# Two heads' 64x64 output tiles in one PSUM bank, taken out by one copy

### Which function is being tuned?

```python
def rwkv7_scan(r, w, k, v, kk, b):
    def step(state, inp):
        r_t, w_t, k_t, v_t, kk_t, b_t = inp
        sa = jnp.einsum('bhvk,bhk->bhv', state, kk_t)
        state = (state * w_t[:, :, None, :] - sa[..., None] * b_t[:, :, None, :]
                 + v_t[..., None] * k_t[:, :, None, :])
        return state, jnp.einsum('bhvk,bhk->bhv', state, r_t)
...
    o = rwkv7_scan(r_h, w_h, k_h, v_h, kk, kk * a_h)
    mean = jnp.mean(o, axis=-1, keepdims=True)
    var = jnp.mean(jnp.square(o - mean), axis=-1, keepdims=True)
    o = ((o - mean) * lax.rsqrt(var + RWKV_GN_EPS)).reshape(bsz, T, D_A) * lnx_w + lnx_b
```

### What does the change do?

Both heads' output tiles are written to one bank, head 0 to its partitions 0 to 63 and head 1 to its partitions 64 to 127, where they were written to the same partitions of two banks. One semaphore event is sent after the last matmul, where each head had its own, and one copy of 128x512 stands where two of 64x512 stood. The counts of both semaphores in a pass fall from 2 to 1. The matmuls, their order and their operands stay.

```diff
-                 m0=1, c1=8, rh=8, c2=8, u=8, c3=8, st=8, ot=2, o=2, m1=1, oc=1, osq=1, m2=1, vl=1, vr=1, y=2, mx=1)
+                 m0=1, c1=8, rh=8, c2=8, u=8, c3=8, st=8, ot=1, o=1, m1=1, oc=1, osq=1, m2=1, vl=1, vr=1, y=2, mx=1)
...
-                                ins = pe.matmul(bank[1 + g][r, i * CR:(i + 1) * CR], lhs, rhs_, start=term == 0, stop=term == 2)
-                                if i == NCH - 1 and term == 2:
-                                    ins.then_inc(S["ot"], 1)
-                    W(pe, "o", 2)
+                                ins = pe.matmul(bank[1][r, i * CR:(i + 1) * CR], lhs, rhs_, start=term == 0, stop=term == 2)
+                    ins.then_inc(S["ot"], 1)
+                    W(pe, "o", 1)
                     pe.matmul(bank[6][:], self.con("ones64"), o, start=True, stop=True).then_inc(S["m1"], 1)
...
-                    for g in range(2):
-                        W(dve, "ot", g + 1)
-                        dve.tensor_copy(o[g * CR:(g + 1) * CR, :], bank[1 + g][g * CR:(g + 1) * CR, :]).then_inc(S["o"], 1)
+                    W(dve, "ot", 1)
+                    dve.tensor_copy(o, bank[1][:]).then_inc(S["o"], 1)
```

### What did one profiled run look like?

How to read it: one execution, slowest core, us unless ns; L and a number is a source line. 1 busy time by engine, 2 the same in 40 slices (tenths; PEclk the granted TensorE clock), 3 DMA queues, 4 the chain that set the end, 5 groups by cost and what they waited for, 6 DMA issues and landing times. The chain is left out here.

```text
span 1655.3 us, 16763 instructions
## 1 busy us (share of the span) xinstructions
PE 1416.0 (86%) x6161; PEld 873.9 (53%) x6161; DVE 572.3 (35%) x1020; ACT 441.9 (27%) x728; POOL 108.2 (7%) x158
## 2 busy tenths in 40 slices
PE   5996978969785999999999997699859999999960
PEld 3444747556474554857648566345535454454520
DVE  3237254261721004454364553221341111211217
ACT  4154343242331014425244243011201111111102
POOL 0000000000000001001010010000011222222110
PEclk9997989989886999999999998799959999999985
DMA  5100010000001101000010000560038999898907
GB/s 201 47 0 1 1 40 0 0 0 0 1 1 46 45 1 38 1 26 13 2 36 0 0 0 1 203 208 39 26 120 297 321 335 315 312 323 312 328 28 314
DMA packets 114248, 164.72 MB, mean 100 GB/s; under 512 B 12086, under 2 KB 97436, under 8 KB 108956
## 3 DMA queue, kind: packets, MB, share of 16 engines
q1 hardware_dynamic: 104988, 147.33, 25.6%
q0 software_dynamic: 9216, 16.80, 2.7%
HBM read 155.71 MB, written 25.17 MB: 109 GB/s over the span
## 5 line engine op out<-in xcount | busy, mean ns | idle before, releaser
L675 PE MATMUL bank<-hT_or_x,gdn_w 128*128 128x512 f32 x384 | 175.4, 594 | 2.1 <-ACT gdn_raw L574 2.1
L1377 PE MATMUL bank<-rt_w_out,mixT 128*128 128x512 f32 x256 | 114.3, 607 | 5.5 <-DMA rt_w_out<-w_out 5.5
L1672 PE MATMUL bank<-w_gate_up_early,ex_xt 128*128 128x512 f32 x256 | 115.6, 605 | 1.8 <-DVE ex_xt L1774 1.8
L1672 PE MATMUL bank<-mixT,ex_xt 128*128 128x512 f32 x256 | 112.5, 592 | 0.0
L675 PEld LDWEIGHTS bank<-hT_or_x,gdn_w 128*128 128x128 f32 x384 | 68.6, 190 | 68.2 <-issue 64.6
L1741 ACT ACTIVATE ex_xt<-bank 128x512 f32<-128x512 f32 x32 | 19.1, 597 | 291.6 <-PE bank L1666 291.6
L991 PE MATMUL bank<-hT_or_x,rwkv_w 128*128 (+1 forms) x192 | 91.0, 593 | 0.0
L1377 PEld LDWEIGHTS bank<-rt_w_out,mixT 128*128 128x128 f32 x256 | 49.3, 194 | 66.1 <-issue 60.3
L1672 PEld LDWEIGHTS bank<-w_gate_up_early,ex_xt 128*128 128x128 f32 x256 | 49.6, 194 | 64.5 <-issue 64.5
L1672 PEld LDWEIGHTS bank<-mixT,ex_xt 128*128 128x128 f32 x256 | 48.6, 190 | 61.2 <-issue 61.2
L1790 DVE COPY ex_hid_t<-bank 128x256 f32<-128x256 f32 x32 | 13.6, 425 | 186.7 <-PE bank L1677 186.7
(11 more groups left out here) (386 smaller groups left out, 2247.7 us busy)
## 6 DMA issues: line engine op xcount, KB each, us to landing
w_gate_up_early<-moe_w_gate SPq DMA_DIRECT2D x16, 1024.0 KB, 5.7
w_gate_up_early<-moe_w_up SPq DMA_DIRECT2D x16, 1024.0 KB, 10.4
w_down_early<-moe_w_down SPq DMA_DIRECT2D x16, 1024.0 KB, 12.2
mixT<-moe_w_gate SPq DMA_DIRECT2D x16, 1024.0 KB, 5.7
mixT<-moe_w_up SPq DMA_DIRECT2D x16, 1024.0 KB, 10.4
ex_w_down<-moe_w_down SPq DMA_DIRECT2D x16, 1024.0 KB, 12.2
fin_y<-expert_rows SPq DMA_DIRECT2D x8, 1024.0 KB, 12.8
gdn_w<-w_in SPq DMA_DIRECT2D x12, 512.0 KB, 3.6
```

The lines of the kernel that those rows point to most:

```text
L675: ins = pe.matmul(self.bank[b0 + half][:], wqkv[:, m, kt, :], self.hT[:, kt, half * HALF:(half + 1) * HALF], start=kt == 0, stop=kt == KT - 1)
L1377: ins = pe.matmul(bank[2 * (i % 2) + half][:], self.mixT[:, kt, i * P:(i + 1) * P], wo[:, kt, half * HALF:(half + 1) * HALF], start=kt == ...
L1672: ins = pe.matmul(bank[gb][:], xt[:, b, kt, :], W[w][0][:, kt, :], start=kt == 0, stop=kt == KT - 1)
```

### How fast was the old version?

| What | Value |
|---|---|
| Median of 3 runs | 1655.72 us (lowest 1655.26) |
| The profiled execution: its own time, its span | 1657.09 us, 1655.3 us |
| TensorE matmul, busy | 1416.0 us (86%) |
| TensorE weight load, busy | 873.9 us (53%) |
| VectorE, busy | 572.3 us (35%) |
| ScalarE, busy | 441.9 us (27%) |
| Mean granted TensorE clock | 0.921 of full speed |

### Did it help?

Change in run time: -0.18%.

| | Before | After |
|---|---|---|
| Median | 1655.39 us (20 runs) | 1652.58 us (20 runs) |
| Ratio, 95% interval | | 0.9982 [0.9975, 0.9989] |
| Profiled execution: its own time, its span | 1657.09 us, 1655.3 us | 1652.84 us, 1650.9 us |
| Granted TensorE clock, mean | 0.921 | 0.923 |

One run of the kernel before, at 3779 us, is an outlier; a median does not feel it. The change makes the kernel 2.8 us faster (0.18%), more than the interval is wide and far less than 2%.

What follows compares the result with a forecast made beforehand. The prediction took the chain output matmuls, copies, mean matmul, group norm to bound each pass's end; 1655.7 us less 2.8 us (0.70 us in each of four passes) gave 1652.9, forecast as 1653.0 us, range 1650.0 to 1657.0 us.

Steps and rivals of the forecast that it cites:

- That the copies' length is on the path: End of each RWKV pass: TensorE waits for the copies, 1.5 us each, 6.0 us in all, so every nanosecond should show.
- That 128 partitions cost what 64 do: Output copy on VectorE: 128 partitions take as long as 64, from a 128x512 operation at 0.69 us.
- The size, 0.70 us a pass: Output copies: one of two in series removed, both together 1.41 us, gains about 0.70 us a pass, 2.8 us in four.
- The way to a slower kernel: Output matmuls: heads sharing one bank run one after the other, 3.05 us doubles each pass, net +9.4 us, 1665 us; 10%.
- the 64 matmuls of 218 ns: First group of output matmuls: 3.05 us to the copy is less than their summed durations, so they were said to overlap.
- The spread: Whole kernel: the rest of the range's width is for the granted clock, whose falls may shift when work moves.

### Why was the prediction right?

**The main cause.** The change takes one of two copies in series off a path on which nothing else runs: in each of four passes TensorE waits for one copy of 128x512 (692 ns) and not for two of 64x512 (688 ns each). The distance from the first output matmul to the mean matmul fell from 4.51 to 3.81 us in passes 1 and 2 and from 4.50 to 3.81 us in pass 3; four times 0.70 is 2.8 us, and the medians differ by 1655.39 - 1652.58 = 2.8 us. (Pass 4 of the two traces shortened by 1.23 us, of which the clock gave about 0.5 us.) Shown from both sides: with one bank kept but two copies in series the kernel took 1.0005 [0.9995, 1.0015] of the time before, with two banks kept but the copies on two engines at once 0.9985 [0.9976, 0.9994].

**That the copies' length is on the path.** The prediction read this from the wait of TensorE, 1.5 us a pass. It held: the wait fell to 0.8 us, and what hangs on it kept its length, from the mean matmul to the next pass's transposes 15.26 us before and after in passes 1 and 2, and to the next stage 14.67 and 14.69 us in pass 4. With four more copies of 128x512 ahead of the one that TensorE waits for the kernel took 1.0053 of the time before, so no slack hides even 2.4 us a pass.

**That 128 partitions cost what 64 do.** The prediction took it from another VectorE operation of 128x512 at 0.69 us. Measured, the copies took 692 and 688 ns.

**The size, 0.70 us a pass.** Right as the measured spacing of the two copies, 1.41 - 0.69 = 0.72 us, less 0.02 us by which the one copy starts later. For two copies of the same partitions it would have been about 0.1 us too much. With two copies of 64x512 in one bank and no wait between them, the first ran from 218.59 for 0.68 us and the second started at 219.31, 0.04 us after the first ended; copies of the same 128 partitions followed each other every 0.60 us, overlapping by 0.08 us. The Trainium skill, "VectorE: DVE Perf Modes", section "Two Vector instructions with no wait between them", says that a VectorE instruction whose input or output starts in another group of 32 partitions than the last one's starts only when the earlier ones have finished. By that rule head 1's copy, at partition 64, is held behind head 0's, at partition 0, and the 0.04 us gap beside the 0.08 us overlap agrees. The kernels here do not separate the start partition from the number of partitions, so this is an agreement and no proof.

**The way to a slower kernel.** The prediction gave 10% to the two heads' matmuls running one after the other because they write to one bank, at 1665 us. It did not happen: 3.05 us before and 3.07 us after from the first output matmul to the copy, 218 ns for a matmul in both. The Trainium skill, "TensorEngine Tiling (Array Packing)", section "Gotcha 1: PSUM Pressure", says that different row tiles cannot use one PSUM bank at the same time and that software must keep them apart. Here head 0 has the rows and output partitions 0 to 63 and head 1 those from 64 to 127, nothing keeps them apart, and the trace shows no time lost by their sharing a bank; by the estimate below they do run partly at once. So for these two tiles the measurement differs from the page's sentence. No run has two row tiles that write the same partitions of a bank, so none says that this would be safe. The argument that the prediction built on the 64 matmuls of 218 ns was weak: it shows that matmuls overlap, but not that those of different heads do, since successive matmuls of one head can overlap too. The rate of the projection matmuls, 0.43 us for 512 columns, is a better measure: at that rate the 96 output records of 64 columns would take 5.2 us one after another, where about 3 us passed. That is an estimate and no test of one head alone; by it the heads run partly at the same time, in one bank as in two, and losing that would have cost about 2.1 us a pass and not the 3.05 us that the prediction put in.

**The spread.** The granted clock was given as what could widen the range. It does explain why single traces differ more than the medians: pass 4 shortened by 1.23 us in the one pair of traces, since 1.7 us of its output matmuls ran at the half clock where 2.9 us had.

### What carries over to other kernels?

When one engine waits for several short copies of another, count the copies in series, not their elements: on VectorE 128 partitions of 512 columns took 692 ns and 64 partitions 688 ns, so laying the outputs of two half-height matmuls under each other on the partitions halved the cost. The same gain was had by giving one copy to an idle engine, with no new layout (0.9985 of the time before). Before trusting a small gain, compare distances between fixed points of one pass in both traces: 0.70 us was exact there, where whole runs scatter by some us.

### What did the runs show of the hardware that was not expected?

- Five copies ahead of a waiting TensorE cost more than their length. After 3.2 us without work its clock fell to 0.50 for a time, and six matmuls took 4.43 us, not 2.74. This came in passes 1 and 3 and not in pass 2, after the same idle time; in pass 4, which has no low-rank matmuls, two matmul records that had taken 1.13 us took 2.08 us at the half clock. All of it is one trace. An idle time of 0.79 us in the changed kernel brought no such fall in the stretch shown.
- Successive VectorE copies of the same 128 partitions start every 0.60 us though each takes 0.68 to 0.69 us, so adding up durations overstates a chain of them by 0.08 us for each copy behind the first. Two copies that start at partition 0 and at partition 64 do not overlap at all, 0.72 us apart.
